# Reordering the stretch up to the first projection of a hybrid attention, long-convolution and expert layer

## The diff under test

The constants are cut in three: `ident`, `ones` and a new column `first` come early; the inverse Fourier constants and all from `mask` on are loaded later from ScalarE's queue. The squares are written into the place of the normed tokens, one tile each, and no longer go through two buffers; their sums go to four column groups of one bank and are added by one more matmul. The third filter layer is computed twice, on partitions 0 to 63 and 64 to 127, and the last layer's weights are laid out on 128 partitions, so that its matmuls alternate between two row groups. The window products have four pairs of buffers in place of two, and the zeroed row is a factor in the product. The weights of the adaptive norm are laid out by rows, so that a row step can begin with its first unit. The order of spectra, row steps, combinations and the normed tokens is changed: the spectra 6 and 7 stand inside the rows of `ada1`, 5 behind their turn, 4 behind the first unit of the projection; the context tokens are normed after the last combinations, when the latent tokens are done.

```diff
-SPECTRUM = [2, 0, 3, 4, 6, 1, 5, 7]
-PARTS = [(0, 0), (1, 0), (0, 1), (1, 1)]
+SPECTRUM = [2, 0, 3, 1, 6, 7, 5, 4]
+PARTS = [(0, 0), (0, 1), (1, 1), (1, 0)]
+EARLY = CON["mask"][0]
@@ places
-        w4 = region(14)[0:64, :]
+        w4 = region(14)[:, 0:1024]
-        sq = region(8)[:, 0:1024].rearrange("p (n t) -> p n t", n=2)
+        sums = region(8)[:, 0:512]
-        htmp = region(6).rearrange("p (n a c) -> p n a c", n=2, a=2)
+        htmp = region(9, 2).rearrange("p (n a c) -> p n a c", n=4, a=2)
@@ squared
-            return sq8[:, k, :] if base else sq[:, k % 2, :]
+            return sq8[:, k, :] if base else hx[:, k, :]
@@ SyncE
-            sp.dma_start(con[:, 2048:], cons[:, 2048:]).then_inc(sem("con_loaded"), 16)
+            sp.dma_start(con[:, 2048:EARLY], cons[:, 2048:EARLY]).then_inc(sem("con_loaded"), 16)
-            sp.dma_start(con[:, 0:1024], cons[:, 0:1024]).then_inc(sem("dft_loaded"), 16)
+            sp.dma_start(con[:, 0:512], cons[:, 0:512]).then_inc(sem("dft_loaded"), 16)
@@ TensorE
-            def rows(s):
+            def rows(s, spectra={}):
-                w = [loaded(i, j) for j in range(4)]
+                out = half(0, 0) if s != 1 else half(4, 0)
                 for k in range(KT):
+                    if k % 2 == 0:
+                        w = loaded(i, k // 2).rearrange("p k n -> p (k n)")
                     for j in range(4):
-                        last = mm(bank[0][32 * j:32 * j + 32, 0:256], csil[:, k, :], w[j][:, k, :],
+                        at = D * (k % 2) + 256 * j
+                        last = mm(out[32 * j:32 * j + 32, :], csil[:, k, :], w[:, at:at + 256],
                                   start=(k == 0), stop=(k == KT - 1))
...
+                    if s == 1 and k in spectra:
+                        spectrum(spectra[k])
+            def square_sums(part):
+                for k in part:
+                    g = 32 * (k % 4)
+                    pe.wait_ge(sem("sq_ready"), k + 1)
+                    mm(bank[5][g:g + 32, :], ones[:, 0:32], squared(0, k), start=(k < 4),
+                       stop=(k >= KT - 4)).then_inc(sem("sq_used"), 1)
             for n in range(2):
                 pe.wait_ge(sem("mlp_sin"), n + 1)
-                mm(bank[4][0:64, 0:256], hwsb[:, 64 + 64 * n:128 + 64 * n], hact[:, 3, :], start=True,
-                   stop=True).then_inc(sem("mlp_mm"), 1)
-                mean_square(0, 5, 512, range(4 * n, 4 * n + 4))
+                for g in range(n + 1):
+                    last = mm(bank[4][64 * g:64 * g + 64, 0:256], hwsb[:, 64 + 64 * n:128 + 64 * n],
+                              hact[0:64, 3, :], start=True, stop=True)
+                last.then_inc(sem("mlp_mm"), 1)
+                square_sums(range(4 * n, 4 * n + 4))
             for n in range(8):
                 t, c = n // 4, (n % 4) // 2 + 2 * (n % 2)
+                if n == 4:
+                    pe.wait_ge(sem("mlp_sin"), 4)
+                    mm(bank[5][:, :], ones, sums, start=True, stop=True).then_inc(sem("mlp_mm"), 1)
...
-                mm(bank[4 * t + c][:, :], hact[:, 3, t * P:t * P + P], w4[:, c * 512:c * 512 + 512],
+                g, at = 64 * (n % 2), n % 4 // 2 * 512
+                mm(bank[4 * t + c][:, :], hact[g:g + 64, 3, t * P:t * P + P], w4[g:g + 64, at:at + 512],
                    start=True, stop=True).then_inc(sem("taps_mm"), 1)
             pe.wait_ge(sem("csil_ready"), 1)
-            pe.wait_ge(sem("taps_win"), 3)
+            pe.wait_ge(sem("taps_win"), 2)
             rows(0)
             pe.wait_ge(sem("dft_loaded"), 16)
-            spectrum(SPECTRUM[0])
+            spectrum(2)
             turn(0)
-            for b in SPECTRUM[1:]:
-                if b == 1:
-                    pe.wait_ge(sem("mod_ready"), 1)
+            for b in (0, 3):
                 spectrum(b)
-            pe.wait_ge(sem("spec_ready"), 2 * PARTS.index((0, 0)) + 2)
-            rows(1)
-            pe.wait_ge(sem("spec_ready"), 2 * PARTS.index((0, 1)) + 2)
+            pe.wait_ge(sem("mod_ready"), 1)
+            spectrum(1)
+            pe.wait_ge(sem("taps_win"), 3)
+            rows(1, {3: 6, 5: 7})
             turn(1)
-            pe.wait_ge(sem("spec_ready"), 8)
-            projection("qk", hxx, tokens=True, arriving=lambda k: (sem("hx_ready"), k + 1))
-            pe.wait_ge(sem("wr_loaded"), 16)
+            spectrum(5)
+            pe.wait_ge(sem("spec_ready"), 4)
+            projection("qk", hxx, units=[0], arriving=lambda k: (sem("hx_ready"), k + 1))
+            pe.wait_ge(sem("mod_ready"), 2)
+            spectrum(4)
+            projection("qk", hxx, units=[1, 2, 3], tokens=True)
+            pe.wait_ge(sem("wr_loaded"), 48)
@@ ScalarE
             sine(0)
-            squares(0, xT, 512, range(4))
+            squares(range(4))
             sine(1)
-            squares(0, xT, 512, range(4, 6))
+            squares(range(4, 8))
             sine(2)
-            squares(0, xT, 512, range(6, 8))
-            root(0, 5, 512)
+            ac.wait_ge(sem("sq_used"), KT)
+            act_fn(sums, bank[5][:, :], ACT.Copy).then_inc(sem("mlp_sin"), 1)
+            ac.wait_ge(sem("mlp_mm"), 4)
+            ac.wait_ge(sem("eps_ready"), 1)
+            act_fn(rstd[:, :], bank[5][:, :], ACT.Sqrt, scale=1.0 / (32 * D), bias=eps).then_inc(sem("rms"), 1)
...
+            ac.dma_start(con[:, 512:1024], cons[:, 512:1024]).then_inc(sem("wr_loaded"), 16)
+            ac.dma_start(con[:, EARLY:], cons[:, EARLY:]).then_inc(sem("wr_loaded"), 16)
             ac.dma_start(wrsb, wr).then_inc(sem("wr_loaded"), 16)
+            ac.wait_ge(sem("spec_mm"), 8)
             ac.dma_start(wgksb, wgk).then_inc(sem("wgk_loaded"), 16)
@@ VectorE
-                if n >= 2:
-                    ve.wait_ge(sem("taps_sum"), n - 1)
-                    ve.wait_ge(sem("pool_step"), n - 1)
...
-                    link(ins)
-                    ins = ve.memset(bwd[0:1, :], 0.0)
+                    ins = ve.scalar_tensor_tensor(out=bwd, in0=bank[4 * t + 2 + c][:, :], scalar=C("first"),
+                                                  in1=win[:, t, cs], op0=ALU.mult, op1=ALU.mult)
...
             ve.wait_ge(sem("rms"), 1)
-            link(ve.reciprocal(rstd[:, :], rstd[:, :]))
             turn(0)
-            for n, (a, c) in enumerate(PARTS):        # combinations, all four
-...
-            normalised(hxx, xres, 0)
+            normalised(hxx, xres, 0)                   # with the reciprocal of its half
+            combine(PARTS[:2])
             turn(1)
             ve.wait_ge(sem("mod_ready"), 2)
-            for r, dst in enumerate((hxx, hxc)):
-                if r:
-                    normalised(hxc, xctx, 1)
-...
+            modulated(hxx, 0)
+            combine(PARTS[2:])
+            normalised(hxc, xctx, 1)
+            modulated(hxc, 1)
@@ host
+    for r, name in enumerate(ROUNDS):
+        if name.startswith("ada"):
+            wmix[r] = blocks[name].reshape(4, 2, P, D).transpose(0, 2, 1, 3).reshape(4, P, 2 * D)
```

More of the change, by code:

```diff
@@ L98 @@
 CON, NCON = columns([("dft", 512), ("idft", 512), ("room", 1024), ("ident", 128), ("ones", 128),
-                     ("mask", 512), ("rest", 256), ("after", 128), ("before", 128), ("all16", 128),
+                     ("first", 1), ("mask", 512), ("rest", 256), ("after", 128), ("before", 128), ("all16", 128),
                      ("slot", 128), ("item", 64), ("eye3", 96), ("stack", E + 1), ("krow", E), ("seat", E), ("sort", 2)])
+EARLY = CON["mask"][0]
 def build_program(nc, vecs, cons, xt, zt, hw, hw4, window, wmix, wr, wgk, wrouter, brouter,
@@ L217, in build_program @@
         hwsb = region(7)[0:64, 256:448]
-        hact = region(7)[0:64, 512:1536].rearrange("p (n t) -> p n t", n=4)
-        sq = region(8)[:, 0:1024].rearrange("p (n t) -> p n t", n=2)
+        hact = region(7)[:, 512:1536].rearrange("p (n t) -> p n t", n=4)
+        sums = region(8)[:, 0:512]
         sq8 = region(8).rearrange("p (k t) -> p k t", k=KT)
-        htmp = region(6).rearrange("p (n a c) -> p n a c", n=2, a=2)
+        htmp = region(9, 2).rearrange("p (n a c) -> p n a c", n=4, a=2)
         wrsb = region(12)[:, 0:256].rearrange("p (k n) -> p k n", k=KT)
@@ L447, in rows @@
                 for k in range(KT):
+                    if k % 2 == 0:
+                        w = loaded(i, k // 2).rearrange("p k n -> p (k n)")
                     for j in range(4):
-                        last = mm(bank[0][32 * j:32 * j + 32, 0:256], csil[:, k, :], w[j][:, k, :],
+                        at = D * (k % 2) + 256 * j
+                        last = mm(out[32 * j:32 * j + 32, :], csil[:, k, :], w[:, at:at + 256],
                                   start=(k == 0), stop=(k == KT - 1))
-                        if k == KT - 1:
-                            last.then_inc(sem("unit_done"), 1)
+                    if k % 2:
+                        last.then_inc(sem("unit_done"), 1)
+                    if s == 1 and k in spectra:
```

(102 more changed lines are left out.)

## The program it belongs to

```python
m = jax.nn.silu(cvec) @ w_ada + b_ada              # for c and c_ctx: 6 x 1024 columns, (1024, 6144) weights
hx = rms_norm(x,  norm_mix) * (1.0 + sc1)  + sh1
hc = rms_norm(xc, norm_mix) * (1.0 + csc1) + csh1
p  = hx @ w_in                                     # then hc @ w_in; the first columns are q and k

# the filter: z is (256, 33), order 64
h = jnp.sin(fr * (z @ w1 + b1))
h = jnp.sin(fr * (h @ w2 + b2))
h = jnp.sin(fr * (h @ w3 + b3))
h = h @ w4                                         # (256, 2048)
h_f, h_b = h[:, :1024] * window, h[:, 1024:] * window
k2l = concat([h_f, zeros((1, 1024)), flip(h_b[1:])])
K = rfft(k2l)                                      # wanted much later, by the long convolution
...
out = moe(...)                                     # 32 experts, top 4; up (1024, 2048), down (1024, 1024) each
```

## Where the time went without the edit

| | |
|---|---|
| median of 3 runs | 1472.58 us (1472.19 to 1472.83) |
| profiled execution | 1472.08 us, span 1470.3 us |
| busy share: TensorE, VectorE, ScalarE, GpSimd | 89%, 25%, 18%, 2% |
| chain that ended last, by engine | PE 59%, DMA 17%, SyncE's queue 11%, DVE 7%, ACT 3% |
| same chain, first lines | expert weights 17%, L829 16%, L420 16%, queue L334 11% |
| moved by DMA | 482.50 MB, mean 328 GB/s |

### Profiler output for the unedited kernel

How to read it: one execution, slowest core, us unless ns; L and a number is a source line. 1 busy time by engine, 2 the same in 40 slices (tenths; PEclk the granted TensorE clock), 3 DMA queues, 4 the chain that set the end, 5 groups by cost and what they waited for, 6 DMA issues and landing times.

```text
span 1470.3 us, 29676 instructions
## 1 busy us (share of the span) xinstructions
PE 1304.7 (89%) x11336; PEld 680.5 (46%) x11337; DVE 360.6 (25%) x993; ACT 263.9 (18%) x469; POOL 24.6 (2%) x17
## 2 busy tenths in 40 slices
PE   7999999999999999987776788797889989979985
PEld 3788777787888533422221232231323314313332
DVE  5400234931112422211111121121122212212223
ACT  3000942111100211110110111111112111111211
POOL 1000000000030000000000000000000000000000
PEclk9999999999999899988897798898999989989997
DMA  9722355526366587999999999999999999999896
GB/s 355 314 72 76 115 201 201 204 90 226 115 204 265 215 343 321 423 421 422 422 421 422 422 421 422 421 423 422 420 422 421 422 423 421 422 422 377 336 421 244
DMA packets 68790, 482.50 MB, mean 328 GB/s; under 512 B 7660, under 2 KB 9037, under 8 KB 10734
## 3 DMA queue, kind: packets, MB, share of 16 engines
q1 hardware_dynamic: 68236, 480.33, 80.4%
q10 hardware_dynamic: 386, 1.32, 0.3%
q0 software_dynamic: 128, 0.26, 0.1%
HBM read 480.83 MB, written 1.05 MB: 328 GB/s over the span
## 4 chain that ended last, share of the span: by engine, by line
PE 59%; DMA 17%; SPq 11%; DVE 7%; issue 3%; ACT 3%; DVEq 0%; ACTq 0%
DMA mem<-in_wexp 17%; PE bank L829 16%; PE bank L420 16%; SPq L334 11%; PE bank L864 9%; PE bank L430 5%; PE bank L784 3%; PE bank L843 1%; DVE mem L1588 1%; DVE mem L1592 1%; DVE mem L1583 1%; PE bank L438 1%; PE bank L873 1%; PE bank L449 1%; ACT L982 1%
## 5 line engine op out<-in xcount | busy, mean ns | idle before, releaser
L829 PE MATMUL bank<-mem 128*32 128x512 f32 x3264 | 428.2, 660 | 104.4 <-DMA mem<-in_wexp 101.8
L420 PE MATMUL bank<-mem 128*128 128x256 f32 x1280 | 282.5, 381 | 1.7 <-DVE mem L1239 1.7
L829 PEld LDWEIGHTS bank<-mem 128*32 128x32 f32 x3264 | 97.3, 114 | 395.0 <-DMA mem<-in_wexp 225.6
L420 PEld LDWEIGHTS bank<-mem 128*128 128x128 f32 x1280 | 243.2, 191 | 39.8 <-issue 7.3
L864 PE MATMUL bank<-mem 128*32 128x256 f32 x3264 | 203.4, 384 | 9.0 <-DMA mem<-in_wexp 8.3
L1582 DVE TENSOR_SCALAR mem<-bank 128x256 f32<-128x256 f32 x51 | 21.6, 424 | 486.5 <-PE bank L829 486.5
L864 PEld LDWEIGHTS bank<-mem 128*32 128x32 f32 x3264 | 90.7, 109 | 99.5 <-issue 43.7
L1120 ACT ACTIVATE mem<-mem 128x256 f32<-128x256 f32 x51 | 21.3, 417 | 443.0 <-DVE mem L1582 443.0
L1120 ACT ACT_TABLE_LOAD x51 | 65.4, 1283 | 44.4 <-issue 44.0
L784 PE MATMUL bank<-mem 32*128 32x256 f32 x832 | 59.6, 399 | 12.7 <-ACT mem L1127 10.1
L430 PE MATMUL bank<-mem 128*128 128x256 f32 x320 | 69.7, 379 | 0.0
(11 more groups left out here) (283 smaller groups left out, 789.8 us busy)
## 6 DMA issues: line engine op xcount, KB each, us to landing
mem<-in_wexp SPq DMA_DIRECT2D x384, 1024.0 KB, 25.8
mem<-in_wmix SPq DMA_DIRECT2D x68, 1024.0 KB, 5.3
mem<-in_xt SPq DMA_DIRECT2D x4, 512.0 KB, 7.1
mem<-in_window SPq DMA_DIRECT2D x1, 1024.0 KB, 12.0
out_t<-mem SPq DMA_DIRECT2D x8, 128.0 KB, 1.8
mem<-in_cons SPq DMA_DIRECT2D x1, 897.5 KB, 4.9
mem<-in_bup ACTq DMA_DIRECT2D x3, 256.0 KB, 7.3
mem<-in_hw SPq DMA_DIRECT2D x1, 512.0 KB, 10.2
```

What stands on the lines that cost most here:

```text
L420: last = mm(half(j, m), w[:, k, m * P:m * P + P], rhs[:, k, :], start=(k == 0), stop=(k == KT - 1))
L829: last = mm(bank[0][32 * q:32 * q + 32, :], xe[:, k % 2, k // 2, :], w[:, q * 512:q * 512 + 512], start=False, stop=(k == KT - 1))
```

## Forecast, written ahead of the run

Waits for transfers, filter chain and norm rows bound the front, then TensorE, then expert weights from about 600 us. Projection 8.5 us earlier less 0.9 for a spectrum: 1472.6 - 7.6 = 1465.0 us, 8 in 10 between 1461.0 and 1469.5.

## On the chip

Change in run time: -0.58%.

| | before | after |
|---|---|---|
| median | 1472.51 us (4 runs) | 1463.51 us (1462.64 to 1465.3, 4 runs) |
| ratio, 95% interval | | 0.9942 [0.993, 0.9954] |
| profiled span | 1470.3 us | 1463.5 us |

The kernel is 9.0 us faster, by the interval between 6.8 and 10.3 us. The profiled execution of after was the longest of its four (1465.3 us), so the two spans differ by less than the medians.

What follows compares the result with a forecast made beforehand.

Steps and rivals of the forecast that it cites:

- three terms of the sum: Start of the projection at 39.1: last norm unit landing at 35.8, last rows about 0.5 us, 2.8 us to the projection.
- the steps of the sum: Projection start 8.5 us earlier, less 0.9 us for one spectrum now inside the projection, leaves 7.6 us.
- The filter should be ready some 8 us earlier, and the rows wait for their weights instead: Before the second norm rows: filter some 8 us earlier, as only four of eight spectra stand ahead; rows then wait for weights.
- The last unit lands at 35.8: Second norm rows' last weights: 13.7 MB queued would land at 38.3 us; 1.05 MB less takes off 2.5 us: 35.8.
- The last rows take 0.5 us, then 2.8 us to the projection: After the last norm weights: about 0.5 us of rows, then the unchanged 2.8 us, so the projection starts at 39.1.
- VectorE fits, normalising and combinations end at 35: VectorE ahead of the projection: normalising and the first two combinations, about 8 us, end at 35.
- One spectrum inside the projection costs 0.9 us: Inside the first projection: one spectrum moved there takes 0.9 us off the 8.5 us gain, leaving 7.6.
- I expect a like dip of the clock: First projection unit: a dip like the granted clock 0.78 before, up to 2 us more if TensorE trickles behind the weights.
- A shift at the front reaches the end in full: Front to kernel end: earlier TensorE work releases the expert weight stream, so a front shift should reach the end in full.

## Afterwards

### Why the prediction was right, and where its steps missed

- **Outcome.** 1465.0 us was predicted (1461.0 to 1469.5), 1463.51 us measured; faster, as forecast. That the number came so near is partly luck: three terms of the sum were off by 0.6 to 0.8 us and partly cancelled, and the clock gave some more. By the steps of the sum, as measured, the gain is 7.84 - 0.86 = 6.98 us, where 7.6 was predicted. The measured 9.0 has an interval from 6.8 to 10.3, and two traces of the kernel before lose a further 1.7 and 0.9 us to a low clock. Three experiments that delayed the start of the changed kernel by 2.5 to 5.0 us, less that delay, point to 1463.8 to 1464.7 us for it. What remains is within the scatter of four runs.
- **Main cause: the arrival of the norm weights, not the work ahead of them, now sets the start of the projection, and it starts 7.84 us earlier (39.76 against 47.60 us).** The last piece of rows begins at 36.66 us, when its unit lands. With the short constants made long again (1.05 MB more), it began 2.54 us later and the kernel took 1466.99 us. With the rows held until the whole round was there, the same unit had landed by 36.41 us, the start was 4.97 us later and the kernel took 1469.63 us. The 7.84 us have two parts: that unit lands 3.70 us earlier (36.62 against 40.32), and from its landing to the projection it takes 3.14 us in place of 7.28, as one quarter of the rows (1.07 us) comes behind it and not all of them (3.66 us).
- **"The filter should be ready some 8 us earlier, and the rows wait for their weights instead": right.** The last product ends 8.3 us earlier, and the rows wait for their weights. Alone the faster filter is worth little: with only the filter's front changed the kernel took 1469.28 us, because the first rows then sat 5.03 us waiting for their whole round, and the last unit of the second round landed at 38.98 us, 0.1 us before its rows began. With all but the front changed it took 1467.40 us. The start of the projection moved by 2.12 us with the front alone, by 4.19 without it and by 7.84 with both, so the two bring 1.5 us more together than apart. I had expected the rest alone to be stuck at VectorE; it was TensorE's order of rows and spectra.
- **"The last unit lands at 35.8": 0.8 us too early, by two errors that partly cancel.** The engines had moved 13.5 MB by 36.62 us (368 GB/s), 0.8 MB more than the 12.64 MB counted up to that unit: later transfers ran beside it, and that is worth 2.0 us at 421 GB/s. The same count put the unit of before at 38.3, and it landed at 40.32. A sum of bytes in order of issue gives the earliest time. Against this, the queue was faster than assumed (365 GB/s up to 35 us, not 352), which is worth 1.1 us. With the filter's front alone, and the same bytes ahead, the unit landed 1.3 us earlier than before. The weights of the last filter layer landed 2.1 to 2.5 us after the tokens in four traces with 64 partitions and 1.3 us after them in four with 128, which is most of it; that this layout is the cause is argued, as no run changes it alone. By the Trainium skill, DMA: Bandwidth & Descriptors, section on queues, rings and completion order, transfers of one queue need not complete in the order of issue. In the trace of after the four units of the round did land in order, at 29.16, 31.64, 34.13 and 36.62 us.
- **"The last rows take 0.5 us, then 2.8 us to the projection": both sizes off, in opposite directions.** The last piece takes 1.07 us. From its end to the projection it is 2.0 us, since in the 2.8 us of before VectorE was still normalising until 46.5 us, after the turned rows were ready at 45.87. The sum 36.66 + 1.07 + 2.03 gives the measured 39.76, where 39.1 was predicted.
- **"VectorE fits, normalising and combinations end at 35": right**, they end at 35.7, and VectorE then stands idle for 2.99 us until the turned rows come.
- **"One spectrum inside the projection costs 0.9 us": right**, 0.86 us in the chain.
- **"I expect a like dip of the clock": wrong, and worth 1.7 us in the trace.** Before, the granted clock was 0.50 from 49 to 52 us. After, it was 1.00 from 14 to 55 us. Start of the projection to the low-rank matmuls behind it took 43.29 us before and 42.47 after with a spectrum more: 43.29 - (42.47 - 0.86) = 1.68 us. The shift of the low-rank matmuls is 7.84 - 0.86 + 1.68 = 8.66 us. The fall doesn't belong to that place: a second trace of the unchanged kernel had its fall in the first rows (5.35 us in place of 3.66), none at the projection, and its low-rank matmuls at 90.10. Against that trace after is 7.9 us ahead, and against the kernel before with the gap ahead of the projection filled by spare matmuls, whose trace has no fall (low-rank matmuls at 89.57), 7.3 us. By the Trainium skill, TensorE: Matmul & The Clock Gate, Part 1 on the clock gate, the rise of the clock early in a kernel comes after a different number of matmuls in different runs of one kernel. These two traces of one kernel differ in the same way in where the clock falls.
- **"A shift at the front reaches the end in full": right, within 1 to 2 us.** Median less the start of the low-rank matmuls is 1381.6 us before, 1381.3 after, and between 1381.5 and 1382.4 in the four experiments that moved the front and the one that filled the gap, though that start moves by over 8 us. This sets a median beside one trace. Within each trace, from that start to the end of the span takes 1379.2 to 1380.7 us in the seven others and 1381.3 in after, whose profiled run was the longest of its four.

### What to carry to other kernels

Ahead of the first large matmuls, count what the queue must bring before the last needed byte, and lay out weights so that their consumer can work on each piece as it lands. Here the weights lie by contraction rows and not by output columns; with that layout, starting the rows on each unit and not on the whole round was worth 5.0 us of start. Put work that nothing needs yet (spectra, combinations, context tokens) into the waits or behind the first units; no run here takes this new order away by itself, so its share is open. Move constants of later stages off the early queue: 1.05 MB there were 2.54 us once transfers set the pace. Look at the rate of the queue in short windows too: a load of 0.52 MB on 64 partitions stood in all four slow stretches (278 to 296 GB/s over 10 to 15 us), and none was there with it on 128. Shortening one chain alone shows its gain only as far as the next wait, so look for that wait first.

### What the runs showed that I had not expected

- Between 16 and 100 us the granted clock falls to 0.50 for about 3 us in five of the eight traces: both of before, and those with the filter's front alone, with the long constants and with the rows held for their round. TensorE had sat idle for 1.73, 1.49, 5.03, 1.42 and 4.47 us right ahead of the work in which the fall came. But gaps of 1.73 us (second trace of before), 1.49 us (first trace of before) and 1.41 us (after) went by without one, so the length of the idle stretch right ahead does not tell which. A fall costs up to 1.7 us of TensorE's time: the first rows take 5.27 to 5.35 us in place of 3.66. It costs the kernel nothing where a wait for weights follows: with the long constants and with the rows held, TensorE still waited 0.37 and 2.55 us later on.
- Two row groups nearly halve the taps, in f32 as well: sixteen matmul instructions took 7.13 us before, and two bursts of eight took 1.99 us each after, 1.8 times as fast. By the Trainium skill, TensorE: Matmul & The Clock Gate, Part 3 on packing small matmuls, matmuls in different row groups run at the same time; the trace agrees.
- The reciprocal on VectorE is dear for its size: 3.35 us for 512 columns, 1.74 for 256. Halving it, so that the latent tokens need only their half, took 1.6 us off VectorE's work ahead of the projection. VectorE then waits 2.99 us there, so no run shows a gain from it.
